# Prompt attention with half transpositions and GpSimd scaling, in an inference step on one Trainium2 core

## The chip, the cores and the metric

The kernel runs on one core of one Trainium2 chip. The core has a matrix engine (TensorE, PE in the profile; its weight loads are PEld), a vector engine (VectorE, DVE), a scalar engine (ScalarE, ACT), GpSimd (POOL) and a queue engine (SyncE, SP) that issues DMAs. Each works through its own list of instructions in order and waits for the others by semaphores. Matrix products go to PSUM, eight banks of 128 partitions by 2 KB; the other data lie in SBUF. The metric is the time of one execution on the device in microseconds, lower being better.

## The reference, cut to what matters

The reference is one inference step of a two-layer decoder, for a prompt of 512 rows and for eight single new rows. Layer 0 is an attention with three branches (compressed, selected and window keys) that gates add up; layer 1 is a state space model; each has an MLP. The change is in layer 0's attention for the prompt:

```python
def nsa_attend(q, q_rot, gates, q_pos, kc, vc, kblk, vblk, kw, vw, kw_pos):
    s_c = einsum('bqkgd,bckd->bkgqc', qg, kc) * scale          # compressed keys
    p_c = masked_softmax(s_c, mask_c);  o_c = einsum(p_c, vc)
    ...
    s_s = einsum('bkgqd... selected blocks') * scale           # selected keys
    p_s = masked_softmax(s_s, mask_s);  o_s = einsum(p_s, v_sel)
    s_w = einsum('bqkgd,blkd->bkgql', qrg, kw) * scale         # window keys
    p_w = masked_softmax(s_w, mask_w);  o_w = einsum(p_w, vw)
    return gk[..., 0, :] * o_c + gk[..., 1, :] * o_s + gk[..., 2, :] * o_w
```

(The einsum lines are shortened.) There are 16 query heads of 64, four key heads, and so four query heads to a key head. With 512 rows the selected blocks are all blocks and the window reaches over all rows, so both branches are a causal softmax over up to 512 keys, each with keys and values of its own.

## The kernel before

The run goes through stages, each a block at whose end all engines meet: the projection, the compression of the keys and values of prompt and cache (`stage_compress`), the attention of the prompt (`stage_prompt_attention`), that of the new rows, the MLPs and the state space layer. The order of all instructions is written out by hand.

The prompt attention is cut into `NU` = 64 units. A unit is one pair of query heads (`hp`, 8), one branch (`kind`, selected or window) and one tile of 128 query rows (`i`); the four tiles of a group come in the order 3, 0, 2, 1, so a unit has 512, 128, 384 or 256 key columns. Two pairs of heads share a key head, which makes 16 units to each of them. For a unit n:

- TensorE makes the scores of both heads (`scores`, L2139), each with 64 rows of the array, into one of two pairs of PSUM banks (0 to 3). It may do so when VectorE has lowered unit n - 2.
- VectorE adds the mask, writes the sum to SBUF (`att_p`) and keeps each row's minimum of the negated scores (L2290, "lowering"), once for each head; ScalarE makes the exponentials and their sums (L2353).
- VectorE takes the reciprocal of the sums (L2299), multiplies it by the gate (L2302) and scales the first head's probabilities (L2304); ScalarE scales the second head's (L2360).
- TensorE transposes the probabilities 128 by 128 (`turn`, L2150), into bank 4 for the first head and bank 5 for the second, three units later (`LAG`); before it does it waits until the unit before has been copied out of that bank. ScalarE copies the first head's (`keep_even`, L2332), VectorE the second's (`keep_odd`, L2232).
- After each group of four units TensorE multiplies the transposed probabilities with the values (`values`, L2166), two units after the last transposition (`LAG_PV` 5), into bank 6 or 7 by turns. After the second group of a pair of heads it adds the compressed branch (L2174), and ScalarE copies the output away (L2372).

Between these stand the steps of the compressed branch, once for each key head: least, subtraction, exponentials, sums, weighing, on VectorE and ScalarE, at set units of the 16, then a transposition by TensorE into bank 7 (`turn_c`, L2183) and ScalarE's copy of it (L2368).

GpSimd clears and fills two small tiles at the start of the stage and then reads 32 page numbers into registers (`read_table`), which it wants in the attention of the new rows. SyncE reads its own and loads the first of their keys. In the compression GpSimd has work only at the beginning (L1904 and `queries_pool`), and TensorE transposes in halves there already (L1951): 64 rows of the array each, the results to two banks.

Of the kernel before, what the change touches and what calls it, by code (L numbers as in the profile page):

```python
# [19 lines left out]
P = 128  # L20
D = 1024
SEQ = 512
# [1804 lines left out]
def stage_compress(c):  # L1827
# [17 lines left out]
    with ExitStack() as mine:  # L1845
# [241 lines left out]
def stage_prompt_attention(c, cache):  # L2087
# [9 lines left out]
    LAG, LAG_PV = 3, 5  # L2097
    PR = 4
# [5 lines left out]
    scored, lowered, exped, recip, weighed = (c.sem(f"att_{x}") for x in ("scored", "lowered", "exped", "recip", "weighed"))  # L2104
    scaled, turned, kept = ([c.sem(f"att_{x}_{par}") for par in ("even", "odd")] for x in ("scaled", "turned", "kept"))
    o_filled, o_kept = c.sem("att_o_filled"), c.sem("att_o_kept")
    with ExitStack() as mine:
# [5 lines left out]
        low = c.buf("att_low", [P, 4, 2], ctx=mine)  # L2113
        tot = c.buf("att_tot", [P, 4, 2], ctx=mine)
# [11 lines left out]

        def unit(n):
            return n // (2 * QT), n // QT % 2, ORDER[n % QT]

        with nc.Block() as block:  # L2130
            @block.tensor
            def _(pe):
                def scores(n):
                    hp, kind, i = unit(n)
                    if n >= 2:
                        pe.wait_ge(lowered, 2 * n - 2)
                    for par in range(2):
                        rows = slice(par * HD, par * HD + HD)
                        mm = nc.tensor.matmul(ps[:, 2 * (n % 2) + par, 0:(i + 1) * P], c.qrT[rows, hp, i * P:(i + 1) * P],  # L2139
                                              kT[rows, kind, hp // 2, 0:(i + 1) * P], start=True, stop=True)  # L2140
# [12 lines left out]
                def values(n):  # L2153
# [10 lines left out]
                    for j in range(QT):  # L2164
                        for par in range(2):
                            mm = nc.tensor.matmul(ps[par * HD:(par + 1) * HD, 6 + hp % 2, j * P:SEQ],  # L2166
                                                  c.kv[:, j, 1 + kind, KVW + h * HD:KVW + (h + 1) * HD],
                                                  pT[:, kind, par, j, j * P:SEQ], start=(kind == 0 and j == 0), stop=False)
                    if kind == 1:
                        if hp % 2 == 0:  # L2170
                            pe.wait_ge(c_kept, h + 1)
                        if hp == 0:
                            pe.wait_ge(v_spread, GRP)
                        mm = nc.tensor.matmul(ps[:, 6 + hp % 2, :], vcz[:, h, hp % 2], pcT[:, h, :], start=False, stop=True)  # L2174
# [36 lines left out]
                for n in range(2, NU + LAG_PV):  # L2211
                    if n < NU:
                        scores(n)
                    if n == LAG:
                        pe.wait_ge(c_masked, 4)
                    if LAG <= n < NU + LAG:
                        turn(n - LAG)
                    if n == QT + 3:
                        pe.wait_ge(c_masked, 2 * NKV)
                    if n % (4 * QT) == 2 * QT + 3 and n < NU:  # L2220
# [5 lines left out]
            def _(dve):  # L2226
                def keep_odd(n):
                    hp, kind, i = unit(n)
                    dve.wait_ge(turned[1], n + 1)
                    if n // QT >= 2:  # L2230
                        dve.wait_ge(o_filled, n // QT - 1)
                    nc.vector.tensor_copy(pT[:, kind, 1, 0:i + 1, i * P:(i + 1) * P],  # L2232
                                          ps[:, 5, 0:(i + 1) * P].rearrange("p (j q) -> p j q", q=P)).then_inc(kept[1], 1)
# [48 lines left out]
                for n in range(NU + LAG):  # L2282
                    if n < NU:
# [3 lines left out]
                        for par in range(2):  # L2287
                            if n >= PR:
                                dve.wait_ge(turned[par], n - PR + 1)
                            nc.vector.tensor_tensor_reduce(pr[:, n % PR, par, 0:w], ps[:, 2 * (n % 2) + par, 0:w], c.causal[:, SEQ - w:SEQ], 1.0,  # L2290
                                                           3e38, ALU.add, ALU.min, low[:, n % 4, par:par + 1]).then_inc(lowered, 1)
                    if n >= LAG:
                        keep_odd(n - LAG)
# [18 lines left out]
                    if n < NU:  # L2312
                        h, r = divmod(n, 4 * QT)
                        if r == QT:
                            least_c(h)
                        if r == QT + 1:
                            lower_c(h)
                        if r == QT + 3:
                            total_c(h)
                        if r == 2 * QT:  # L2320
                            weight_c(h)
                        if r == 2 * QT + 1:
# [3 lines left out]
            def _(act):  # L2326
                def keep_even(n):
                    hp, kind, i = unit(n)
                    act.wait_ge(turned[0], n + 1)
                    if n // QT >= 2:  # L2330
                        act.wait_ge(o_filled, n // QT - 1)
                    nc.scalar.copy(pT[:, kind, 0, 0:i + 1, i * P:(i + 1) * P],  # L2332
                                   ps[:, 4, 0:(i + 1) * P].rearrange("p (j q) -> p j q", q=P)).then_inc(kept[0], 1)
# [11 lines left out]
                for n in range(NU + LAG_PV + 1):  # L2345
                    if LAG <= n < NU + LAG:
                        keep_even(n - LAG)
# [1432 lines left out]
```

## Time and profile before

| | us |
|---|---|
| median of 3 runs (1604.8 to 1608.44) | 1607.97 |
| profiled execution: its time | 1606.71 |
| profiled execution: its span | 1605.1 |
| TensorE busy in the span | 1518.3 |
| VectorE busy | 878.5 |
| ScalarE busy | 443.9 |
| GpSimd busy | 279.9 |

The span runs from the first to the last instruction. The prompt attention lies between 304.9 and 475.8 us of it. A TensorE instruction's end is modelled, and the next may start a little before it; what a step costs in a row of steps is therefore read from start to start.
### The profile page before, as it was taken

How to read it: one execution, taken by the hardware profiler on the slowest of the kernel's cores; microseconds unless marked ns; L12 is line 12 of the kernel's file. 1: busy time of each engine (PE TensorE's matmuls, PEld its weight loads, DVE VectorE, ACT ScalarE, POOL GpSimd, SP SyncE). 2: the span in 40 equal slices, each digit the busy share in tenths (PEclk: the TensorE clock that was granted, in tenths of full speed). 3: DMA queues.
4: the chain of work that ended last, by engine and by line, in shares of the span. 5: the costliest groups of instructions: out<-in, count | busy, mean ns of one | idle time of the engine just before them, and what ended most of it. 6: DMA issues, size and time to landing. Idle time of an engine off the chain costs nothing. (4 is left out here: it accounts for less than half of the span.)

```text
span 1605.1 us, 24391 instructions
## 1 busy us (share of the span) xinstructions
PE 1518.3 (95%) x9007; PEld 1204.7 (75%) x9007; DVE 878.5 (55%) x2029; ACT 443.9 (28%) x1125; POOL 279.9 (17%) x360
## 2 busy tenths in 40 slices
PE   7999998989987799999999999898999999999997
PEld 6844687844445388888888888778888888888886
DVE  2322133588864388655466771683275556766514
ACT  3001133488862025333320000234251111000001
POOL 0000210000015232999200004464000000000000
PEclk9999989999998799999999999999999999999998
DMA  6119246030019862546334421332212123222201
GB/s 197 53 54 262 76 132 192 2 106 1 1 32 340 302 155 79 195 146 218 137 106 138 138 92 60 154 162 82 85 53 105 54 104 106 79 87 97 79 27 53
DMA packets 140120, 182.20 MB, mean 114 GB/s; under 512 B 30826, under 2 KB 99250, under 8 KB 138978
## 3 DMA queue, kind: packets, MB, share of 16 engines
q1 hardware_dynamic: 136194, 170.15, 32.3%
q0 software_dynamic: 3808, 10.49, 1.9%
q8 instruction: 72, 1.18, 0.3%
q14 instruction: 46, 0.38, 0.1%
HBM read 163.49 MB, written 29.69 MB: 120 GB/s over the span
## 5 line engine op out<-in xcount | busy, mean ns | idle before, releaser
L291 PE MATMUL psum<-xT,l_w 128*128 128x260 f32 x384 | 88.2, 392 | 4.5 <-PEq L116 3.4
L945 PE MATMUL psum<-xT,l_w 128*128 128x260 f32 x384 | 88.6, 393 | 2.6 <-PEq L116 2.6
L1639 PE MATMUL psum<-proj_w,xT 128*128 128x512 f32 x192 | 90.7, 606 | 0.0
L291 PEld LDWEIGHTS psum<-xT,l_w 128*128 128x128 f32 x384 | 74.7, 195 | 17.0 <-issue 5.0
L945 PEld LDWEIGHTS psum<-xT,l_w 128*128 128x128 f32 x384 | 75.5, 197 | 15.0 <-issue 2.7
L1966 PE MATMUL psum<-cmp_xt,cmp_w 64*128 64x256 f32 (+2 forms) x640 | 79.3, 394 | 0.3 <-DVE cmp_xt L1893 0.3
L961 PE MATMUL psum<-l_up_t,l_w_sums 128*128 128x260 f32 x336 | 78.2, 382 | 0.0
L2353 ACT ACTIVATE att_p<-att_p,att_low 128x512 f32<-128x512 f32 (+3 forms) x128 | 70.9, 556 | 9.5 <-DVE att_low L2290 9.0
L961 PEld LDWEIGHTS psum<-l_up_t,l_w_sums 128*128 128x128 f32 x336 | 63.8, 190 | 9.8
L2150 PEld LDWEIGHTS psum<-ident,att_p 128*128 128x128 f32 x320 | 34.6, 141 | 46.0 <-issue 39.7
L1966 PEld LDWEIGHTS psum<-cmp_xt,cmp_w 64*128 64x128 f32 x640 | 67.2, 218 | 1.6 <-DVE cmp_xt L1893 0.5
L1173 ACT ACTIVATE l_hidden<-l_tmp 128x260 f32<-128x260 f32 x64 | 26.6, 420 | 144.9 <-DVE l_tmp L1298 144.8
L2150 PE MATMUL psum<-ident,att_p 128*128 128x128 f32 x320 | 52.2, 286 | 14.0 <-DVE att_pT L2232 6.5
L2290 DVE CUSTOM_DVE_ANT_0 att_p<-psum,causal 128x512 f32<-128x512 f32 (+3 forms) x128 | 57.5, 487 | 13.4 <-PE psum L2139 13.4
L307 PE MATMUL psum<-xT,l_w 128*128 128x260 f32 x272 | 62.9, 382 | 0.0
L1604 PE MATMUL psum<-xT,proj_w 128*128 128x260 f32 x256 | 60.0, 394 | 3.1 <-ACT hT L1671 2.8
L961 PE MATMUL psum<-xT,l_w 128*128 128x260 f32 x272 | 62.9, 382 | 0.0
L307 PE MATMUL psum<-l_up_t,l_up_w_sums 128*128 128x260 f32 x264 | 61.4, 382 | 0.0
L961 PE MATMUL psum<-xT,l_w_sums 128*128 128x260 f32 x256 | 60.4, 382 | 0.0
L1604 PEld LDWEIGHTS psum<-xT,proj_w 128*128 128x128 f32 x256 | 50.0, 196 | 11.5 <-ACT hT L1671 2.9
L1639 PEld LDWEIGHTS psum<-proj_w,xT 128*128 128x128 f32 x192 | 33.7, 190 | 33.0 <-issue 32.9
L961 PEld LDWEIGHTS psum<-xT,l_w 128*128 128x128 f32 x272 | 51.7, 190 | 7.9
(549 smaller groups left out, 3176.1 us busy)
## 6 DMA issues: line engine op xcount, KB each, us to landing
l_w<-in_mlp_w SPq DMA_DIRECT2D x16, 2048.0 KB, 8.6
l_w<-in_mlp_w SPq DMA_DIRECT2D x32, 1024.0 KB, 5.2
proj_w<-in_nsa_w_in SPq DMA_DIRECT2D x4, 2048.0 KB, 8.9
cmp_raw<-in_cache_kv_cmp SPq DMA_DIRECT2D x32, 256.0 KB, 3.0
xT<-in_cache_kv_cmp SPq DMA_DIRECT2D x32, 256.0 KB, 2.9
sa_more<-in_cache_kv_sel POOLq DMA_DIRECT2D x52, 128.0 KB, 7.6
sa_more<-in_cache_kv_sel SPq DMA_DIRECT2D x44, 128.0 KB, 8.4
l_w<-in_nsa_w_o SPq DMA_DIRECT2D x2, 2048.0 KB, 12.0
```

The lines of the kernel that those rows point to most:

```text
L291: mm = nc.tensor.matmul(ps[:, n % 8, 0:HALF], w[s][:, k, m * P:(m + 1) * P], src[:, kk, cols(h)], start=(kk == 0), stop=(kk == last))
L307: mm = nc.tensor.matmul(ps[:, bank, 0:HALF], left(k), right(k), start=(fresh and k == 0), stop=(ends and k == KC - 1))
L945: mm = nc.tensor.matmul(ps[:, n % 8, 0:HALF], w[s][:, k, m * P:(m + 1) * P], src[:, kk, cols(h)], start=(kk == 0), stop=(kk == last))
L961: mm = nc.tensor.matmul(ps[:, bank, 0:HALF], left(k), right(k), start=(fresh and k == 0), stop=(ends and k == KC - 1))
L1173: nc.scalar.activation(hid[:, tile, cols(h)], tmp[:, i % 4], ACT.Square).then_inc(hid_done, 1)
L1604: mm = nc.tensor.matmul(ps[:, step % 6, 0:HALF], w[:, j, k, m * P:(m + 1) * P], c.xT[:, k, h * HALF:(h + 1) * HALF], start=(k == 0), stop= ...
L1639: mm = nc.tensor.matmul(ps[:, step % 6, :], c.xT[:, k, t * P:(t + 1) * P], w[:, i % 2, k, :], start=(k == 0), stop=(k == KD - 1))
L1966: mm = nc.tensor.matmul(ps[:, 4 + i % 2 * 2 + z, 0:n], w1[z * HD:(z + 1) * HD, i % 2, t].rearrange("p r e -> p (r e)"), xt[z * HD:(z + 1) ...
L2150: mm = nc.tensor.transpose(ps[:, 4 + par, j * P:(j + 1) * P], pr[:, n % PR, par, j * P:(j + 1) * P], c.ident[:])
L2290: nc.vector.tensor_tensor_reduce(pr[:, n % PR, par, 0:w], ps[:, 2 * (n % 2) + par, 0:w], c.causal[:, SEQ - w:SEQ], 1.0, 3e38, ALU.add, ALU ...
L2353: nc.scalar.activation(pr[:, n % PR, par, 0:w], pr[:, n % PR, par, 0:w], ACT.Exp, scale=-1.0, bias=low[:, n % 4, par:par + 1], accum_out=t ...
```

## The change

Transpositions are done in halves of 64 rows of the probabilities: each makes 64 columns, and the upper and the lower half go to two banks, a pair for even units (3, 4) and one for odd units (5, 6). The copies out are split by half and no longer by head: VectorE copies the first half of both heads, ScalarE the second. A transposition waits until the unit two before it has been copied.

The scores have three banks left (0 to 2), taken in turn by head and not by unit; scores of unit n wait for the lowering of the first head of unit n - 1. The output has one bank, 7, which it shares with the transposed compressed weights.

GpSimd scales both heads, by reciprocal and gate in one operation (L2388 of the changed kernel); VectorE's gate product and both earlier scalings are gone. `LAG` is 4 and `LAG_PV` 6, the buffers of probabilities are 5 instead of 4. The compressed branch's steps stand at earlier units: least and subtraction at units 1 and 2 of the 16 (before 4 and 5), sums and weighing at 4 to 6 (before 7 to 9), its exponentials at 3 (before 6), its transposition and the copy of it at 8 (before 11). GpSimd reads its page numbers in the compression.

```diff
-def stage_compress(c):
+def stage_compress(c, cache):
...
                 queries_pool(pool)
+                cache.read_table(pool, "pool")
...
-    LAG, LAG_PV = 3, 5
-    PR = 4
+    LAG, LAG_PV = 4, 6
+    PR = 5
...
+        def score_bank(n, par):
+            return (2 * n + par) % 3
+
+        def turn_bank(n, z):
+            return 3 + n % 2 * 2 + z
+
+        def turned_back(n, z):
+
+            hp, kind, i = unit(n)
+            src = ps[:, turn_bank(n, z), :].rearrange("p (w j q) -> p w j q", w=2, q=HD)[:, :, 0:i + 1]
+            return pT[:, kind, :, 0:i + 1, i * P + z * HD:i * P + (z + 1) * HD], src
...
-                    if n >= 2:
-                        pe.wait_ge(lowered, 2 * n - 2)
+                    if n >= 1:
+                        pe.wait_ge(lowered, 2 * n - 1)
...
                         pe.wait_ge(scaled[par], n + 1)
-                        if n >= 1:
-                            pe.wait_ge(kept[par], n)
+                        if n >= 2:
+                            pe.wait_ge(kept[par], n - 1)
+                    for par in range(2):
                         for j in range(i + 1):
-                            mm = nc.tensor.transpose(ps[:, 4 + par, j * P:(j + 1) * P], pr[:, n % PR, par, j * P:(j + 1) * P], c.ident[:])
+                            for z in range(2):
+                                rows, at = slice(z * HD, (z + 1) * HD), (par * QT + j) * HD
+                                mm = nc.tensor.transpose(ps[:, turn_bank(n, z), at:at + HD], pr[rows, n % PR, par, j * P:(j + 1) * P],
+                                                         c.ident[rows, rows])
                         mm.then_inc(turned[par], 1)
...
-                        if hp >= 2:
-                            pe.wait_ge(o_kept, hp - 1)
-                        if hp % 2 == 1:
+                        if hp >= 1:
+                            pe.wait_ge(o_kept, hp)
+                        if hp % 2 == 0:
                             pe.wait_ge(c_kept, h + 1)
...
-                            mm = nc.tensor.matmul(ps[par * HD:(par + 1) * HD, 6 + hp % 2, j * P:SEQ],
+                            mm = nc.tensor.matmul(ps[par * HD:(par + 1) * HD, 7, j * P:SEQ],
...
-                    if n % (4 * QT) == 2 * QT + 3 and n < NU:
+                    if n % (4 * QT) == 2 * QT and n < NU:
                         turn_c(n // (4 * QT))
...
-                        nc.vector.reciprocal(tot[:, m % 4], tot[:, m % 4]).then_inc(recip, 1)
-                        dve.wait_ge(recip, m + 1)
-                        gate = c.gates[:, i, :].rearrange("p (h w) -> p h w", w=3)[:, 2 * hp:2 * hp + 2, 1 + kind]
-                        nc.vector.tensor_mul(tot[:, m % 4], tot[:, m % 4], gate).then_inc(weighed, 1)
-                        dve.wait_ge(weighed, m + 1)
-                        nc.vector.tensor_scalar(pr[:, m % PR, 0, 0:w], pr[:, m % PR, 0, 0:w], tot[:, m % 4, 0:1], None, ALU.mult).then_inc(scaled[0], 1)
+                        nc.vector.reciprocal(tot[:, m % PR], tot[:, m % PR]).then_inc(recip, 1)
...
-                        act.wait_ge(weighed, m + 1)
-                        hp, kind, i = unit(m)
-                        w = (i + 1) * P
-                        nc.scalar.mul(pr[:, m % PR, 1, 0:w], pr[:, m % PR, 1, 0:w], tot[:, m % 4, 1:2]).then_inc(scaled[1], 1)
...
-                cache.read_table(pool, "pool")
+                for n in range(NU):
+                    hp, kind, i = unit(n)
+                    w = (i + 1) * P
+                    pool.wait_ge(recip, n + 1)
+                    for par in range(2):
+                        gate = (2 * hp + par) * 3 + 1 + kind
+                        ve.tensor_scalar(pr[:, n % PR, par, 0:w], pr[:, n % PR, par, 0:w], tot[:, n % PR, par:par + 1],
+                                         c.gates[:, i, gate:gate + 1], ALU.mult, ALU.mult).then_inc(scaled[par], 1)
```

On TensorE, around the transposition of the compressed weights of the first key head (L2183) before; L2139 are scores, L2150 transpositions, L2166 value products:

```order
L2139 MATMUL psum<-att_kT,qrT 128x384 x2
L2150 MATMUL psum<-ident,att_p 128x128 x4
L2139 MATMUL psum<-att_kT,qrT 128x256 x2
L2150 MATMUL psum<-ident,att_p 128x128 x8
L2183 MATMUL psum<-ident,qT 128x128 x4
L2139 MATMUL psum<-att_kT,qrT 128x512 x2
L2150 MATMUL psum<-ident,att_p 128x128 x2
L2166 MATMUL psum<-att_pT,kv 64x512 x2
```

And the same place of the changed kernel, where these are L2199, L2153, L2167 and L2184:

```order
L2153 MATMUL psum<-att_kT,qrT 128x512 x2
L2167 MATMUL psum<-ident,att_p 128x64 x16
L2199 MATMUL psum<-ident,qT 128x128 x4
L2153 MATMUL psum<-att_kT,qrT 128x128 x2
L2167 MATMUL psum<-ident,att_p 128x64 x4
L2184 MATMUL psum<-att_pT,kv 64x512 x2
L2184 MATMUL psum<-att_pT,kv 64x384 x2
```

The transposition has moved from behind the 256-column unit's scores to behind the 512-column unit's, each transposition of probabilities has become two of 64 columns, and between the compressed weights and the value products there is now one small unit.

On VectorE, around the weighing of the compressed branch (L2254) before; L2290 are lowerings with the reads of their accumulators, L2232 the copies out:

```order
L2232 COPY att_pT<-psum 128x3x128
L2299 RECIPROCAL att_tot<-att_tot 128x2
L2302 TENSOR_TENSOR att_tot<-att_tot,gates 128x2
L2304 TENSOR_SCALAR att_p<-att_p,att_tot 128x512
L2254 TENSOR_TENSOR qT<-qT,attc_tot 128x512
L2290 ISA att_p,att_low<-psum,causal 128x384
L2290 ISA att_low 128x1
```

And the same place of the changed kernel, where these are L2267, L2303 and L2246:

```order
L2303 ISA att_p,att_low<-psum,causal 128x384
L2303 ISA att_low 128x1
L2246 COPY att_pT<-psum 128x2x3x64
L2310 RECIPROCAL att_tot<-att_tot 128x2
L2267 TENSOR_TENSOR qT<-qT,attc_tot 128x512
L2303 ISA att_p,att_low<-psum,causal 128x256
L2303 ISA att_low 128x1
```

The gate product and the scaling are gone from between the reciprocal and the weighing, and the weighing stands ahead of the 256-column unit's lowerings instead of the 384-column unit's.

## Rows read from the trace of the kernel before

**Rows 1.** Busy by stretch: length, PE, PEld, DVE, ACT, POOL, clock, DMA, GB/s.

```profile
304.90:475.81 170.91, 155.58 (x944) 86.62 (x944) 140.90 (x560) 139.58 (x413) 1.77 (x4) 0.98 0.08 26
...
341.38:379.50 38.12, 35.64 (x218) 18.65 (x217) 33.17 (x137) 32.89 (x101) 0.00 (x0) 1.00 0.07 24
...
417.68:455.80 38.12, 35.65 (x218) 18.67 (x217) 33.16 (x137) 32.89 (x101) 0.00 (x0) 1.00 0.00 1
...
320.00:330.00 10.00, 7.30 (x34) 3.63 (x33) 9.69 (x39) 8.00 (x25) 0.00 (x0) 0.83 0.31 93
```

**Rows 2.** Waits, 341.38 to 455.8: us, times, longest.

```profile
PE psum L2150 <- DVE att_pT L2232: 3.7, 9, 0.8
```

**Rows 3.** TensorE in order of time: start, us, instruction.

```profile
383.23 1.12 PE L2174 MATMUL psum<-qT,attc_vcz 128*128 128x512 f32 x2
...
384.28 0.49 PE L2139 MATMUL psum<-att_kT,qrT 64*128 64x128 f32 x4
...
389.08 1.13 PE L2139 MATMUL psum<-att_kT,qrT 64*128 64x512 f32 x4
...
390.14 0.44 PE L2150 MATMUL psum<-ident,att_p 128*128 128x128 f32 x2
...
390.58 2.38 PE L2166 MATMUL psum<-att_pT,kv 128*64 128x512 f32 x16
...
392.88 0.49 PE L2139 MATMUL psum<-att_kT,qrT 64*128 64x128 f32 x4
...
393.31 0.88 PE L2150 MATMUL psum<-ident,att_p 128*128 128x128 f32 x6
...
394.11 0.92 PE L2139 MATMUL psum<-att_kT,qrT 64*128 64x384 f32 x4
...
417.15 0.60 PE L2183 MATMUL psum<-ident,qT 128*128 128x128 f32 x4
```

**Rows 4.** All engines in order of time, from 384 us.

```profile
384.82 0.29 DVE L2290 CUSTOM_DVE_ANT_0 att_p<-psum,causal 128x128 f32<-128x128 f32 x1 [1.79 <-PE psum L2139]
...
385.25 0.08 DVE L2290 DVE_READ_ACCUMULATOR2_ANT att_low<- 128x1 f32 x1
...
385.51 0.30 PEld L2139 LDWEIGHTS psum<-att_kT,qrT 64*128 64x128 f32 x4 [0.17 <-DVE att_low L2290]
```

**Rows 5.** By shape, 304.9 to 470: busy us, mean ns, idle before.

```profile
L2290 DVE CUSTOM_DVE_ANT_0 att_p<-psum,causal 128x512 f32<-128x512 f32 x32 | 20.8, 686 | 1.9 <-PE psum L2139 1.9
...
L2290 DVE CUSTOM_DVE_ANT_0 att_p<-psum,causal 128x384 f32<-128x384 f32 x32 | 16.5, 552 | 0.0
...
L2290 DVE CUSTOM_DVE_ANT_0 att_p<-psum,causal 128x256 f32<-128x256 f32 x32 | 12.2, 419 | 0.0
...
L2232 DVE COPY att_pT<-psum 128x384 f32<-128x384 f32 x15 | 8.3, 556 | 2.8 <-PE psum L2150 2.8
...
L2299 DVE RECIPROCAL att_tot<-att_tot 128x2 f32<-128x2 f32 x64 | 10.0, 156 | 1.1 <-ACT att_p L2353 1.1
...
L2280 DVE TENSOR_TENSOR qT<-qT,attc_low 128x512 f32<-128x512 f32 x4 | 2.7, 686 | 0.0
...
L2353 ACT ACTIVATE att_p<-att_p,att_low 128x512 f32<-128x512 f32 x32 | 22.8, 716 | 4.4 <-DVE att_low L2290 4.3
...
L2368 ACT COPY qT<-psum 128x512 f32<-128x512 f32 x4 | 2.3, 567 | 0.0
```

**Rows 6.** TensorE in the compression, in order of time.

```profile
285.48 0.66 PE L1951 MATMUL psum<-ident,cmp_raw 64*128 64x64 f32 x15
```

**Rows 7.** GpSimd by line and shape, whole span.

```profile
L2378 POOL MEMSET attc_vcz<- 128x1024 f32 x1 | 1.0, 956 | 0.0
...
L2377 POOL MEMSET attc_kcz<- 128x256 f32 x1 | 0.3, 311 | 97.7 <-POOLq L1901 97.7
...
L3220 POOL TENSOR_TENSOR sd_m<-sd_m,sd_tmp 128x576 f32<-128x576 f32 x8 | 13.1, 1638 | 0.6
```

**Rows 8.** VectorE by line and shape, 600 to 700, GpSimd working.

```profile
L659 DVE TENSOR_TENSOR l_up_w_sums<-l_up_w_sums,l_w 128x512 f32<-128x512 f32 x4 | 5.9, 1466 | 0.3
```

More of the change, by code:

```diff
@@ L2103, in stage_prompt_attention @@
         c.sem(f"attc_{x}") for x in ("scored", "masked", "least", "subbed", "exped", "link", "weight", "scaled", "turned", "kept"))
-    scored, lowered, exped, recip, weighed = (c.sem(f"att_{x}") for x in ("scored", "lowered", "exped", "recip", "weighed"))
-    scaled, turned, kept = ([c.sem(f"att_{x}_{par}") for par in ("even", "odd")] for x in ("scaled", "turned", "kept"))
+    scored, lowered, exped, recip = (c.sem(f"att_{x}") for x in ("scored", "lowered", "exped", "recip"))
+    scaled, turned = ([c.sem(f"att_{x}_{par}") for par in ("even", "odd")] for x in ("scaled", "turned"))
+    kept = [c.sem(f"att_kept_{half}") for half in ("first", "second")]
     o_filled, o_kept = c.sem("att_o_filled"), c.sem("att_o_kept")
@@ L2226, in _, with keep_first @@
             def _(dve):
-                def keep_odd(n):
-                    hp, kind, i = unit(n)
+                def keep_first(n):
                     dve.wait_ge(turned[1], n + 1)
+                    dst, src = turned_back(n, 0)
                     if n // QT >= 2:
                         dve.wait_ge(o_filled, n // QT - 1)
-                    nc.vector.tensor_copy(pT[:, kind, 1, 0:i + 1, i * P:(i + 1) * P],
-                                          ps[:, 5, 0:(i + 1) * P].rearrange("p (j q) -> p j q", q=P)).then_inc(kept[1], 1)
+                    nc.vector.tensor_copy(dst, src).then_inc(kept[0], 1)
                 def total_c(h):
@@ L2313, in _ @@
                         h, r = divmod(n, 4 * QT)
+                        if r == 1:
+                            least_c(h)
+                        if r == 2:
+                            lower_c(h)
                         if r == QT:
-                            least_c(h)
+                            total_c(h)
                         if r == QT + 1:
[L2317 to L2320, printed above, removed]
                             weight_c(h)
-                        if r == 2 * QT + 1:
+                        if r == QT + 2:
                             weigh_c(h)
@@ L2326, in _, with keep_second @@
             def _(act):
-                def keep_even(n):
-                    hp, kind, i = unit(n)
-                    act.wait_ge(turned[0], n + 1)
+                def keep_second(n):
+                    act.wait_ge(turned[1], n + 1)
+                    dst, src = turned_back(n, 1)
                     if n // QT >= 2:
                         act.wait_ge(o_filled, n // QT - 1)
-                    nc.scalar.copy(pT[:, kind, 0, 0:i + 1, i * P:(i + 1) * P],
-                                   ps[:, 4, 0:(i + 1) * P].rearrange("p (j q) -> p j q", q=P)).then_inc(kept[0], 1)
+                    nc.scalar.copy(dst, src).then_inc(kept[1], 1)
                 for n in range(4):
@@ L2353, in _ @@
                             nc.scalar.activation(pr[:, n % PR, par, 0:w], pr[:, n % PR, par, 0:w], ACT.Exp, scale=-1.0,
-                                                 bias=low[:, n % 4, par:par + 1], accum_out=tot[:, n % 4, par:par + 1]).then_inc(exped, 1)
-                    if 1 <= n <= NU:
-                        m = n - 1
-                        act.wait_ge(weighed, m + 1)
-                        hp, kind, i = unit(m)
-                        w = (i + 1) * P
-                        nc.scalar.mul(pr[:, m % PR, 1, 0:w], pr[:, m % PR, 1, 0:w], tot[:, m % 4, 1:2]).then_inc(scaled[1], 1)
-                    if n % (4 * QT) == QT + 2 and n < NU:
+                                                 bias=low[:, n % PR, par:par + 1], accum_out=tot[:, n % PR, par:par + 1]).then_inc(exped, 1)
+                    if n % (4 * QT) == QT - 1 and n < NU:
                         h = n // (4 * QT)
@@ L2364, in _ @@
                         nc.scalar.activation(sc[:, h], sc[:, h], ACT.Exp, scale=-1.0).then_inc(c_exped, 1)
-                    if n % (4 * QT) == 2 * QT + 3 and n < NU:
+                    if n % (4 * QT) == 2 * QT and n < NU:
                         h = n // (4 * QT)
@@ L2371, in _ @@
                         act.wait_ge(o_filled, 2 * (hp + 1))
-                        nc.scalar.copy(c.oT[:, hp, 0:SEQ], ps[:, 6 + hp % 2, :]).then_inc(o_kept, 1)
+                        nc.scalar.copy(c.oT[:, hp, 0:SEQ], ps[:, 7, :]).then_inc(o_kept, 1)
             @block.gpsimd
```

24 lines of the change are left out of this document (10 added, 14 removed).

## The prediction

> **What bounds the kernel now.** I read the chain of waits first, then the stage by busy time, then one period of it in order of time. The chain lies almost wholly in later stages; since a block's end holds all engines back, what the prompt attention gains or loses is gained or lost by the run. The stage lasts 170.91 us [rows 1] and from its thirteenth unit on repeats every 16 units: two such periods take 38.12 us each and the one between them 417.68 - 379.50 = 38.18, with TensorE busy 35.64 of 38.12, VectorE 33.17 and ScalarE 32.89. No engine is far behind another. TensorE is the fullest, and among the waits between engines those that it shows ahead of transpositions end with a copy out of PSUM: nine times in the three periods with VectorE's, 3.7 us in all [rows 2].
>
> I call the units of one group of four, by width, A (512), B (128), C (384), D (256). TensorE's prices are starts to next starts in [rows 3]: scores of A 390.14 - 389.08 = 1.06 us and of B 393.31 - 392.88 = 0.43 (until their result is out: 1.13, 0.49, and 0.92 for C); the 16 value products 392.88 - 390.58 = 2.30; the product with the compressed values, in every second group, 384.28 - 383.23 = 1.05. A transposition of 128 rows costs (0.88 - 0.44)/4 = 0.11 us.
>
> **The change, part by part.**
>
> *Scaling.* VectorE loses per group the gate product and the scaling of one head, ScalarE the scaling of the other. That shortens two engines which end few waits. GpSimd gets 128 operations, 2,560 columns per group. No row has this operation on GpSimd. Bounds: a fill, 0.96 us for 1,024 columns, so 2.4 us per group; a two-input product, 1.64 us for 576 [rows 7], so 7.3. Both are under the 8.2 to 9.3 us that a group will take (below), and a scaled unit is wanted three units later; I take 7.3, the dear end, and it costs nothing. If it were over 9.3, it would be the bound. The Trainium skill, GPSIMD Engine Reference, section "Engine selection", speaks against the move: elementwise work belongs on VectorE, since GpSimd is about half as fast with two inputs; its section 3.1 has 512 elements in 769 ns, by which the group would be an estimated 3.8 us and the sum the same.
>
> *Half transpositions.* In the compression, 15 of them take 0.66 us [rows 6], 0.044 each. A period has 80 full ones now (8.8 us) and 160 halves then (7.0 us): 1.8 us less TensorE work. With 0.14 us of hand-over (394.11 - 393.31 = 0.80 for six full ones, less 6 x 0.11), A's 16 halves are 0.84 us, B's four 0.32 to 0.36 (two full ones 0.44 before); I take 0.36. The copy out has as many columns as before, so I leave its time. With two pairs of banks a transposition no longer waits for the copy just before it, so the waits of [rows 2] go.
>
> *Three score banks.* This pays for the pairs, and here I expect the gain to go. Before, scores waited for the lowering (scores plus mask, with its minimum) two units back; now for the first head of the unit just before. So between two units' scores lies: scores out, 0.05 us to VectorE (384.28 + 0.49 to 384.82), the lowering, 0.18 us back (385.25 + 0.08 to 385.51) [rows 3, 4]. With lowerings of 0.69, 0.55, 0.42 and 0.29 [rows 4, 5]:
> A to B: 1.13 + 0.05 + 0.69 + 0.18 = 2.05 us; TensorE itself needs 1.06 + 0.84 = 1.90.
> B to C: TensorE binds, 0.43 + 0.36 + 2.30 = 3.09, or 4.14 with the compressed product.
> C to D: 0.92 + 0.05 + 0.55 + 0.18 = 1.70.
> D to A: VectorE is late. In C it begins at 0.97, and two lowerings (0.47 each, since the accumulator's read, 0.08 of the 0.55 [rows 4], lies under the next instruction), the copy (0.48) and the reciprocal (0.16) end at 2.55 [rows 5]; D's first lowering and the way back make 2.55 + 0.42 + 0.18 = 3.15 after C's start, so 1.45 after D's.
> Groups: 8.29 and 9.34 us. Two of each make 35.26 against 38.14. So far a gain of 2.9 us per period.
>
> *The compressed scores' steps.* They are moved earlier. The subtraction of the least and the weighing now stand on VectorE behind C's reciprocal, ahead of D's lowering, that is in the chain just walked: 2 x 0.69 [rows 5] = 1.38. The others fall in A and B, where VectorE has over a microsecond to spare before C's scores. In unit A of the third of the four groups that share a key head TensorE turns the compressed weights (0.53 us, 417.15 to the period's start at 417.68 [rows 1, 3]): 1.90 + 0.53 = 2.43, 0.38 more than 2.05. Their bank is now the value products' own, so these wait for ScalarE's copy, which stands behind A's copy and both exponentials: 1.90, then 0.25 until the last transposition is out (0.44 less two at 0.11, and the way), 0.47 for the copy, 2 x 0.715, then 0.57 [rows 5] (the first copy has the same shape, less 0.1 under the next instruction) and the way back, taken as VectorE's 0.18: 4.80. TensorE would be there at 2.43 + 0.43 + 0.36 = 3.22. It stands 1.58 us, with C's scores queued behind the waiting products, and VectorE and ScalarE in turn wait for those. The period: 35.26 + 1.38 + 0.38 + 1.58 = 38.60 against 38.14, so +0.46, over three periods +1.4 us.
>
> *Ends.* At the start the pipe fills one unit deeper and two compressed steps come earlier, but the missing scaling shortens VectorE's first rounds. TensorE idles there and had a clock of 0.83 between 320 and 330 us [rows 1], the 1.2 GHz level for a third of it; more gaps keep it there longer. Bounds -1 and +3 us, I take +1, near to no change. At the end no scores stand in the way, and the last transpositions are short and need no VectorE scaling: of the 475.81 - 455.80 = 20.0 us that follow [rows 1], bounds -3 and 0; I take -1.5. The output bank is freed three units before it is wanted, so that costs nothing; if ScalarE's copy were late, it would be TensorE's wait again. GpSimd's 32 page numbers are read while it waits for the compression to end, 97.7 us of idle now [rows 7]: nothing, unless they took longer than that. They no longer stand ahead of its scaling.
>
> *Sum.* +1.4 + 1 - 1.5 = +0.9 us on 1606.71, the profiled execution's own time, 1607.6; that execution is 1.26 us under the median of the runs, so 1608.9 beside the median. I predict 1609 us: no change.
>
> **Rivals.**
>
> *Faster: TensorE keeps its pace.* If the lowerings come sooner than in my chain, since VectorE has less to do, only TensorE's own work is left: (38.12 - 35.64 + 1.8) x 4 = 17 us less, 1591. For it: what VectorE and ScalarE lose stands today in the same queues as the lowerings and exponentials. Against: none of it stands between a lowering and the scores that it now releases, and the wait for ScalarE's copy stays. Half of it is likelier: 1599.
>
> *Slower: GpSimd and VectorE block each other.* A VectorE sum of two SBUF tensors, 128x512, takes 0.69 us here and 1.47 in the stretch where GpSimd works [rows 5, 8]. Where GpSimd is still scaling when the subtraction or the weighing comes, each is 0.78 us later, in the chain: 8 x 0.78 = 6.2 us, 1615; with the whole start bound 1617. It decides from the point where two scalings of A outlast the time from their go (about 4.3 us after A's start, when the exponentials, ended at 1.90 + 0.25 + 0.47 + 1.43 = 4.05, have had their reciprocal) to VectorE's step (2.05 + 3.09 + 2.55 = 7.7): 1.7 us each. By the two-input row a 512-wide one takes 1.5, so I hold it possible, not likely. The Trainium skill, SBUF — State Buffer, section "Who interferes with whom", makes this an exclusive lock that whichever began first holds for its whole instruction, and only against a VectorE instruction with two SBUF inputs (or one in a two-port mode), so that the lowerings, with one input from PSUM, would go free. By that rule the rival stays at 1615.
>
> *The change does not do what it says*: the halves might run one behind the other. At half of 0.11 us each, A would need 1.06 + 16 x 0.055 + 0.14 = 2.08 us of TensorE, 0.03 over its chain, and B 0.04 more, about 1 us in all: 1610, inside the forecast's case, because the chain and not TensorE sets the step.
>
> **How the numbers follow.** About 0.3%, 4.8 us, is what a measurement of this kernel can tell from no change. Chances: my forecast, whose bounds are 1607.97 -+ 4.8, 1603 to 1613, 0.48; the faster rival, 1591 to 1603, 0.26; the slower, 1613 to 1619, 0.26. These are the chances of no change, faster and slower too. The range, 1597 to 1618, leaves out the far end of the faster case and a little at the top.
>
> **What would show it.** Right: periods of 38 to 39 us with TensorE busy clearly less than 35 of them; TensorE's scores released by VectorE's lowering in A, C and D, and a wait of about 1.5 us before the value products once in 16 units; GpSimd busy under 80% of the stage. Wrong: periods near 35 us (the chain overlaps better), GpSimd's scaling as the last releaser of transpositions, lowerings longer than 0.69 us (a lock after all), or a stage end that moves by over 5 us.

## The result, and the profile after

The changed kernel takes 1601.41 us (median of 12 runs, 1595.28 to 1608.68) where the kernel before takes 1606.92 (12 runs beside them): ratio 0.9956, 95% interval 0.9936 to 0.9976. It is faster, by about 7 us in the ratio; the forecast was no change. The profiled execution took 1604.14 us, its span 1602.0.

Busy time by stretch in the changed kernel, with the columns of [rows 1]: first from the first scores to the first product of the next stage, then two periods of 16 units:

```profile
312.88:468.64 155.76, 126.70 (x1217) 75.47 (x1217) 102.43 (x424) 106.23 (x343) 79.81 (x128) 0.97 0.09 28
342.70:378.61 35.91, 29.49 (x296) 17.42 (x297) 24.98 (x105) 25.52 (x86) 19.90 (x33) 1.00 0.05 16
...
414.51:450.42 35.91, 29.48 (x297) 17.42 (x297) 24.99 (x105) 25.53 (x86) 19.92 (x33) 1.00 0.00 1
```

The period is 35.91 us, not the 38.60 of the forecast and not the 38.12 of before [rows 1]. No engine is near full: TensorE works 29.5 us of it, VectorE 25.0, ScalarE 25.5, GpSimd 19.9. The whole stretch took 164.07 us before, so it is 8.3 us shorter. TensorE in order of time (start, us, instruction, and in brackets the idle time before it with what ended it):

```profile
378.61 1.13 PE L2153 MATMUL psum<-att_kT,qrT 64*128 64x512 f32 x4 [0.40 <-DVE att_low L2303]
379.57 0.66 PE L2167 MATMUL psum<-ident,att_p 64*128 64x64 f32 x16
380.54 0.49 PE L2153 MATMUL psum<-att_kT,qrT 64*128 64x128 f32 x4 [0.31 <-DVE att_low L2303]
380.87 0.28 PE L2167 MATMUL psum<-ident,att_p 64*128 64x64 f32 x4
381.08 2.37 PE L2184 MATMUL psum<-att_pT,kv 128*64 128x512 f32 x16
...
384.44 0.92 PE L2153 MATMUL psum<-att_kT,qrT 64*128 64x384 f32 x4
...
386.03 0.70 PE L2153 MATMUL psum<-att_kT,qrT 64*128 64x256 f32 x4 [0.30 <-DVE att_low L2303]
...
387.38 1.13 PE L2153 MATMUL psum<-att_kT,qrT 64*128 64x512 f32 x4 [0.40 <-DVE att_low L2303]
```

The chain of the forecast is there: the scores that follow A, C and D wait for VectorE's minimum of that unit, and the value products cover the wait after B. But each link is shorter than forecast: A to B 380.54 - 378.61 = 1.93 us, B to C (with the compressed product) 3.90, C to D 1.59, D to A 1.35.

Of the 8.3 us, the profiled span kept 3.1. The stretch began 0.8 us later, and the attention of the new rows took 84.1 us instead of 79.7, with TensorE at the 1.2 GHz level for some 10 of its last 18 us (granted clock 0.50 from 534.8 to 544 us). Its 64 products there, first in the changed kernel, then in a later run (x_stall) of nearly the same kernel:

```profile
541.30 5.41 PE L2700 MATMUL psum<-sa_more,sa_kT 128*16 128x256 f32 x64
```

```profile
539.22 3.65 PE L2700 MATMUL psum<-sa_more,sa_kT 128*16 128x256 f32 x64
```

Such stretches come and go: the same stage took 79.9 us in that run. Every run lists its mean granted clock, and time follows it. Of all recorded runs, those at 0.975 or more are 37 of 83 of the kernel before, with a median of 1605.5 us, and 6 of 19 of the changed one, with 1595.5. So the stretch's gain does reach the end.

### The profile page after: what moved, and what is told of

The parts are those of the page before. It is cut to its first block and busy times, and to the rows that moved or that the text cites. A ratio compares the mean times of both kernels' runs of the same rounds, so it can differ in the third digit from the quotient of the medians.

```text
span 1602.0 us, 24962 instructions
## 1 busy us (share of the span) xinstructions
PE 1496.5 (93%) x9327; PEld 1195.4 (75%) x9327; DVE 845.8 (53%) x1901; ACT 414.4 (26%) x1061; POOL 360.3 (22%) x488
## 5 line engine op out<-in xcount | busy, mean ns | idle before, releaser
L2388 POOL TENSOR_SCALAR att_p<-att_p,att_tot,gates 128x512 f32<-128x512 f32 (+3 forms) x128 | 79.8, 635 | 75.0 <-DVE att_tot L2310 75.0
L2303 DVE CUSTOM_DVE_ANT_0 att_p<-psum,causal 128x512 f32<-128x512 f32 (+3 forms) x128 | 57.3, 484 | 45.0 <-PE psum L2153 44.9
L2153 PE MATMUL psum<-att_kT,qrT 64*128 64x512 f32 (+3 forms) x256 | 54.7, 505 | 21.7 <-DVE att_low L2303 21.7
L1967 PE MATMUL psum<-cmp_xt,cmp_w 64*128 64x256 f32 (+2 forms) x640 | 74.1, 371 | 0.4 <-DVE cmp_xt L1893 0.4
L1967 PEld LDWEIGHTS psum<-cmp_xt,cmp_w 64*128 64x128 f32 x640 | 61.7, 195 | 1.7 <-DVE cmp_xt L1893 0.5
L1639 PEld LDWEIGHTS psum<-proj_w,xT 128*128 128x128 f32 x192 | 34.6, 196 | 34.4 <-issue 34.4
```

Source lines behind the costliest of these rows:

```text
L1639: mm = nc.tensor.matmul(ps[:, step % 6, :], c.xT[:, k, t * P:(t + 1) * P], w[:, i % 2, k, :], start=(k == 0), stop=(k == KD - 1))
L1967: mm = nc.tensor.matmul(ps[:, 4 + i % 2 * 2 + z, 0:n], w1[z * HD:(z + 1) * HD, i % 2, t].rearrange("p r e -> p (r e)"), xt[z * HD:(z + 1) ...
L2153: mm = nc.tensor.matmul(ps[:, score_bank(n, par), 0:(i + 1) * P], c.qrT[rows, hp, i * P:(i + 1) * P], kT[rows, kind, hp // 2, 0:(i + 1) * ...
L2388: ve.tensor_scalar(pr[:, n % PR, par, 0:w], pr[:, n % PR, par, 0:w], tot[:, n % PR, par:par + 1], c.gates[:, i, gate:gate + 1], ALU.mult, ...
```

## The experiments

Periods are given from stretches at full clock (x_twice has none: 0.72). In x_scale and x_one two of the three periods, in x_banks one, hold a fall to the 1.2 GHz level and are 1.0 to 1.7 us longer. The edits are shown shortened. Theory 1 is at first that the chain now sets the period and that TensorE's shorter work let it.

**One part undone at a time.** x_whole, whole transpositions:

```diff
-  for z in range(2): transpose(ps[:, turn_bank(n, z), at:at + HD], pr[rows, ...], ident[rows, rows])
+  transpose(ps[:, turn_bank(n, par), j * P:(j + 1) * P], pr[:, n % PR, par, j * P:(j + 1) * P], ident)
```

> The changed kernel with one part undone: the weights are transposed in whole tiles of 128 rows again (80 transpositions per period of 16 units instead of 160 halves); banks, lags and GpSimd's scaling stay. Theory 1 (TensorE's own time between two score products came down): a unit of 512 columns then keeps TensorE for 0.96 us of scores and about 1.2 to 1.4 us of eight transpositions, more than the 1.93 us that the link takes in the changed kernel, and a unit of 384 likewise; +0.3 to +0.6 us per group of four units, so 37 to 38.3 us per period instead of 35.9 and 1606 to 1612 us in all. Rival (the gain came from VectorE and ScalarE, which lost 6 and 4.5 us of work per period): the period stays at 35.9 and the time at 1599 to 1603 us.

Measured: 1607.18 us, ratio 1.000 (0.9967 to 1.0033), as the kernel before. One period, and TensorE in it:

```profile
387.48:425.11 37.63, 35.06 (x217) 18.73 (x216) 24.84 (x105) 25.36 (x85) 19.86 (x33) 1.00 0.01 1
```

```profile
387.48 1.13 PE L2153 MATMUL psum<-att_kT,qrT 64*128 64x512 f32 x4
388.54 1.09 PE L2165 MATMUL psum<-ident,att_p 128*128 128x128 f32 x8
389.56 0.49 PE L2153 MATMUL psum<-att_kT,qrT 64*128 64x128 f32 x4
```

No wait is left in the rows: TensorE itself needs 2.08 us from A to B, more than the chain's 1.93. Halves bring it under the chain. They save twice: 16 halves take 0.66 us, eight whole tiles 1.09, and the transpositions start 0.96 instead of 1.06 us after A's scores.

x_scale, scaling and gate product back on VectorE and ScalarE:

```diff
+  nc.vector.tensor_mul(tot[:, m % PR], tot[:, m % PR], gate)
+  nc.vector.tensor_scalar(pr[..., 0, 0:w], pr[..., 0, 0:w], tot[:, m % PR, 0:1], None, ALU.mult)
+  nc.scalar.mul(pr[..., 1, 0:w], pr[..., 1, 0:w], tot[:, m % PR, 1:2])
```

> The changed kernel with the other part undone: the weights are scaled by VectorE (first head) and ScalarE (second head) again, with the product with the gate on VectorE, as in the kernel before; halves, banks and lags stay. Theory 1 (TensorE's own time): VectorE and ScalarE return to 31 us of work in a period of 36, and the lowering of a unit sometimes finds VectorE busy with a scaling, but most of the gain stays: 1601 to 1606 us. Rival (VectorE's and ScalarE's load set the period before): the period goes back to about 38 us and the time to 1606 to 1611 us.

Measured: 1615.87 us, ratio 1.0054 (1.0022 to 1.0086), 38.85 us per period. That is above both expectations, nearest to the rival's, but not for its reason, since VectorE is idle for 5.9 us of the period. It is the place of the work that counts. TensorE's scores of A, and VectorE ahead of A's lowering:

```profile
384.39 1.13 PE L2153 MATMUL psum<-att_kT,qrT 64*128 64x512 f32 x4 [0.93 <-DVE att_low L2303]
```

```profile
385.32 0.42 DVE L2317 TENSOR_SCALAR att_p<-att_p,att_tot 128x384 f32<-128x384 f32 x1
385.66 0.69 DVE L2303 CUSTOM_DVE_ANT_0 att_p<-psum,causal 128x512 f32<-128x512 f32 x1
```

The scores were out at 385.52; the lowering waits for the end of a scaling, and A to B takes 386.41 - 384.39 = 2.02 us, D to A 1.88.

x_four, the score banks of before:

```diff
-  score_bank = (2 * n + par) % 3;   pe.wait_ge(lowered, 2 * n - 1)
+  score_bank = 2 * (n % 2) + par;   pe.wait_ge(lowered, 2 * n - 2)
-  turn_bank = 3 + n % 2 * 2 + z
+  turn_bank = 4 + (2 * n + z) % 3
-  pe.wait_ge(kept[0], n - 1);   pe.wait_ge(kept[1], n - 1)
+  pe.wait_ge(kept[0], n);   pe.wait_ge(kept[1], n - 1)
```

> The changed kernel with four banks for scores (two units deep, as before) and the three others in rotation for the two halves of the transposed weights, so that scores wait for the unit before the last instead of for the first head of the last one. Theory 1 (the links scores, lowering, scores set the period now: TensorE waits 4.9 us of 35.9 for the row minimum): these waits go, TensorE is left with its 29.5 us and new waits for the copies of the halves; the period falls to 32.5 to 35 us and the time to 1589 to 1599 us. Rival (VectorE's and ScalarE's load, or the new rotation of the turned halves, takes the place of these waits): the period stays within 0.5 us of 35.9, 1599 to 1604 us.

Measured: 1612.35 us, ratio 1.0014 (0.9983 to 1.0045), 38.14 us per period: Theory 1's number fails, and so does the rival's (within 0.5 us of 35.9), though the second reason that it gives holds. The waits for the minimum go, and waits for VectorE's copies take their place (7.7 us in ten waits); TensorE, and the VectorE copy that it waits for:

```profile
401.18 0.34 PE L2169 MATMUL psum<-ident,att_p 64*128 64x64 f32 x4 [1.33 <-DVE att_pT L2248]
```

```profile
400.35 0.69 DVE L2248 COPY att_pT<-psum 128x512 f32<-128x512 f32 x1
```

The copy stands behind both lowerings of A. With one and a half pairs of banks for transposed tiles the chain runs scores, two lowerings, copy, transposition: longer than the one it replaced.

**One part alone.** x_table (the page numbers), x_banks (`x_whole` and `x_scale` together) and x_pool (GpSimd's scaling with the banks of before):

> The kernel before with one part of the change alone: GpSimd reads its page numbers at the end of the compression's queries instead of at the start of the prompt attention. Both theories: nothing waits for GpSimd there in the kernel before, and no more than 1 us moves: 1605 to 1609 us, the same as the kernel before. If the reads were what made the kernel faster, it would be 1600 to 1603 us.

> The changed kernel without the halves and without GpSimd's scaling: three banks for scores, two pairs for whole transposed tiles, lags of 4 and 6, and VectorE and ScalarE scale as in the kernel before. Theory 1 (in that order of banks a unit's scores wait for VectorE's lowering, which now stands behind VectorE's scaling, and TensorE has 5 us more of whole transpositions): slower than either undone alone, 40.5 to 43 us per period, 1617 to 1628 us. Rival (the banks alone already give a gain, and the other two parts add to it): below 38.1 us per period, under 1606 us.

> GpSimd's scaling almost alone: four banks for scores and one pair for whole transposed tiles as in the kernel before, lags of 4 and 6. Theory 1 (with one pair of banks for the transposed tiles TensorE waits for VectorE's copy, which stands behind the lowering of the next scores; GpSimd's help shortens neither): 37.5 to 38.7 us per period, as before, 1604 to 1612 us. Rival (VectorE's and ScalarE's load set the period before, and GpSimd takes it away): 36 us per period or less, 1597 to 1602 us.

Measured: 1608.37 us, ratio 1.0002 (0.9973 to 1.0032); 1620.93, ratio 1.0065 (1.0045 to 1.0085), 40.18 us per period, just under Theory 1's bound; 1617.51, ratio 1.0043 (1.0025 to 1.0061), 39.33 us per period, 0.6 over its bound. The page numbers move nothing measurable. Neither the three score banks nor GpSimd's scaling gains alone:

| period, us | scaling on VectorE, ScalarE | on GpSimd |
|---|---|---|
| banks of before, whole tiles | 38.12 (before) | 39.33 |
| three score banks, whole tiles | 40.18 | 37.63 |
| three score banks, halves | 38.85 | 35.91 |

The kernel before differs from the other five in more than its cell says: these have the lags, the one output bank and the compressed steps' order of after, and with them the wait for ScalarE's copy, 1.27 us in x_pool's period. Without it x_pool would be at 38.1, an estimate from these two numbers: no gain, but no loss either. The lags and the fifth buffer were not undone alone.

**The chain and what stands in it.** x_pair waits for both heads' lowerings (`lowered, 2 * n`):

> The changed kernel with one number changed: the scores of a unit wait until both heads of the unit before are lowered, not the first alone. Theory 1 (the links scores, lowering, scores set the period wherever TensorE has no value product): after a unit of 512, 384 or 256 the second head's lowering (0.61, 0.48 and 0.33 us from start to start) comes into the link, after one of 128 the value product covers it; 1.42 us per group, 5.7 per period, 41.6 instead of 35.9, some 1622 to 1628 us in all. Rival (TensorE's, VectorE's and ScalarE's own work sets the period and the waits shown are only slack): below 1 us per period, 1600 to 1605 us.

Measured: 1617.92 us, ratio 1.0068 (1.0022 to 1.0115), 39.86 us per period, +3.95 of the 5.7 expected. TensorE's scores of B and D there:

```profile
384.82 0.49 PE L2153 MATMUL psum<-att_kT,qrT 64*128 64x128 f32 x4 [0.92 <-DVE att_low L2303]
...
390.78 0.70 PE L2153 MATMUL psum<-att_kT,qrT 64*128 64x256 f32 x4 [0.78 <-DVE att_low L2303]
```

A to B grew by 0.61 and C to D by 0.47, as expected, B to C by nothing; D to A by 0.23, not 0.33, and less where the subtraction or the stall stands beside it. The rival falls: the waits are the path.

x_stall (`turn_c` and ScalarE's copy at `n % 16 == QT + 3`, not `2 * QT`) and x_slot (also `lower_c` at r == 1, `weigh_c` at r == 5):

> The changed kernel with the compressed weights transposed and copied one unit earlier (TensorE's turn_c and ScalarE's copy of it at the eighth unit of 16 instead of at the ninth), so that ScalarE's copy is done before the value product that waits for it. Theory 1 (the 1.56 us stall of TensorE is on the path, once per period): the group with it falls from 4.40 to 2.84 us in its second link, the period from 35.9 to 34.3 us, four of them give 6 us: 1594 to 1597 us beside 1601 for the changed kernel. Rival (the stall only stands in for a wait for VectorE or ScalarE that comes later): the period stays above 35.3 us.

> As the run before, and VectorE's subtraction and weighing of the compressed scores moved from the units of 384 to the units of 128, where TensorE has a value product of 2.3 us to cover them. Theory 1: the link from the unit of 256 to the next unit of 512 falls from 1.94 to 1.35 us in two groups of four, 1.2 us per period: about 33.1 us per period, 1589 to 1593 us. Rival (the link after the unit of 128 has no room for 2 us of VectorE's): the period is no shorter than with the earlier copy alone (34.3) or longer.

Measured: 1595.19 us, ratio 0.991 (0.9883 to 0.9937), 34.79 us per period: the fourth group of a period fell from 9.47 to 7.71 us, but the third rose from 9.36 to 10.01. x_slot: 1593.85, ratio 0.9939 (0.9898 to 0.998), 34.76 us: the move brought nothing. TensorE, ScalarE and VectorE in x_slot:

```profile
363.92 0.63 PE L2199 MATMUL psum<-ident,qT 128*128 128x128 f32 x4 [1.08 <-ACT xT L2368]
```

```profile
363.21 0.57 ACT L2368 COPY xT<-psum 128x512 f32<-128x512 f32 x1
```

```profile
386.13 1.23 DVE L2293 TENSOR_TENSOR qT<-qT,attc_low 128x512 f32<-128x512 f32 x1
```

The compressed transposition now waits for ScalarE to empty the output bank, and the subtraction, which took 0.67 us in the changed kernel, takes 1.23 while GpSimd scales a tile of 512. That is the forecast's slower rival on a small scale. By the Trainium skill, SBUF — State Buffer, section "Who interferes with whom", the two engines share a port pair as an exclusive lock, which a VectorE instruction with two SBUF inputs needs too. The trace agrees: GpSimd's two scalings of 512 columns ran from 385.29 to 386.82 us, and the subtraction, begun at 386.13, ended 0.54 us after them.

x_best mends both: ScalarE's output copy ahead of its exponentials, and the subtraction of the next head at r == 13, in a link of 3.90 us.

> The changed kernel with the compressed heads' work put where the trace shows room: the earlier copy of x_stall; ScalarE's copy of a finished output ahead of the exponentials of its unit instead of behind them (x_stall's and x_slot's third group waits 1.08 us for it); VectorE's subtraction and weighing only in the units of 128 whose link has a compressed product too (3.90 us long, where x_slot's subtraction lay in a link of 2.84 and ran out of it), the subtraction of a head therefore half a period earlier. Theory 1: the four groups of a period take 8.77, 7.72, 8.98 and 7.71 us, 33.2 in all instead of 35.9, 11 us over four periods: 1586 to 1591 us. Rival (VectorE's operations run into GpSimd's scalings again, 1.23 us instead of 0.67, and the links stay as long): 34.1 to 34.8 us per period, 1591 to 1596 us.

Measured: 1585.25 us (1584.12 to 1587.97), ratio 0.9845 (0.9811 to 0.988). Its period:

```profile
373.98:407.04 33.06, 29.41 (x297) 17.21 (x297) 25.71 (x105) 25.26 (x86) 20.17 (x33) 1.00 0.01 2
```

The groups take 8.76, 7.71, 8.88 and 7.71 us, within 0.1 of those expected, and the time lies just under the expected 1586. This version beats both kernels.

**GpSimd's scaling.** x_twice multiplies by the reciprocal and by the gate in two operations; x_one leaves the gate product to VectorE; x_imm is x_one with a second operation, times 1.0:

```diff
-  ve.tensor_scalar(pr, pr, tot, gate, ALU.mult, ALU.mult)
+  ve.tensor_scalar(pr, pr, tot, None, ALU.mult); ve.tensor_scalar(pr, pr, gate, None, ALU.mult)   # x_twice
+  ve.tensor_scalar(pr, pr, tot, None, ALU.mult)                                                   # x_one
+  ve.tensor_scalar(pr, pr, tot, 1.0, ALU.mult, ALU.mult)                                          # x_imm
```

> The changed kernel with twice the scaling on GpSimd: it multiplies by the reciprocal and then, in an operation of its own, by the gate (256 scalings instead of 128, 773 to 545 ns each). Theory 1 (GpSimd has room: 20 us of work in a period of 35.9): its work becomes 40.6 us and then sets the period: 40.5 to 42 us, 1620 to 1628 us. Rival (VectorE and GpSimd hold each other up well before that, so VectorE's lowerings, 0.69 us, get longer too): above 43 us, over 1630 us. If the hidden work were less than it looks because of what it does to VectorE, the lowerings would show it.

> The changed kernel with the scaling on GpSimd by one column of factors: VectorE multiplies the reciprocal by the gate first (a product of 2 columns, as in the kernel before), and GpSimd scales by that. Theory 1 (the form with one factor takes 1.56, 1.25, 0.93 and 0.61 us, as in the run that scaled twice): 8.7 us of GpSimd's work per group, and some 0.1 us between units, of 8.98 us on average; GpSimd becomes the bound or nearly so, 36 to 38 us per period instead of 35.9, 1601 to 1610 us. Rival (the twofold run's scalings were long only because two of them on the same tile followed each other): 0.55 to 0.77 us again, the period within 0.4 us of 35.9, 1596 to 1602 us.

> As x_one, but GpSimd's scaling has a second operation, a multiplication by the constant 1.0. Theory 1 (the second operation makes the short form): 0.55 to 0.77 us each and a period of 35.9. Rival (the second column of factors, or only pairs of columns, make it short): 0.6 to 1.6 us each as with one factor, and x_one's period.

Measured: 1748.65 us, ratio 1.085 (1.081 to 1.089), 72.41 us per period; 1604.51, ratio 0.9964 (0.9936 to 0.9992), 36.95 us per period; 1608.1, ratio 0.9994 (0.996 to 1.0029), 36.84. GpSimd's group of 512 columns (count, busy us, mean ns, idle before) in the changed kernel, x_one and x_imm:

```profile
L2388 POOL TENSOR_SCALAR att_p<-att_p,att_tot,gates 128x512 f32<-128x512 f32 x24 | 18.3, 773 | 1.3 <-DVE att_tot L2310 1.3
```

```profile
L2391 POOL TENSOR_SCALAR att_p<-att_p,att_tot 128x512 f32<-128x512 f32 x24 | 37.3, 1564 | 0.0
```

```profile
L2391 POOL TENSOR_SCALAR att_p<-att_p,att_tot 128x512 f32<-128x512 f32 x24 | 16.3, 692 | 4.2 <-DVE att_tot L2314 3.5
```

The second operation makes it short, not the second column. x_twice therefore had 3.5 times the changed kernel's work on GpSimd and lay far above Theory 1's number: GpSimd, 69.4 of 72.4 us, was the bound. The rival's number, over 43 us, does not bear its reason out: the lowerings still took 0.69 us. Yet x_one, with 34.6 us of GpSimd in 36.95, is only 0.1 us per period over x_imm. What both lose against 35.91 is the gate product on VectorE:

```profile
356.28 0.16 DVE L2314 TENSOR_TENSOR att_tot<-att_tot,gates 128x2 f32<-128x2 f32 x1
356.40 0.42 DVE L2303 CUSTOM_DVE_ANT_0 att_p<-psum,causal 128x256 f32<-128x256 f32 x1
```

It stands ahead of D's lowering, in the link from D to A, and each group is 0.21 to 0.26 us longer.

**The stage behind.** x_again, the changed kernel once more:

> The changed kernel as it is, a second profiled execution, to see where the gain of its prompt attention (8.3 us from the first scores to the first product of the next stage) goes. If the attention of the new rows gave part of it back by chance (TensorE at the 1.2 GHz level in its last 18 us, after which the stage took 84.1 us where four other kernels show 79.5 to 82.5): this time 79.5 to 82.5 us there, and a profiled time of 1597 to 1602 us. If it gives it back whenever it starts earlier, because its loads bound it: 83 to 85 us again. The prompt attention itself 155.5 to 156 us by either.

Measured: 1596.3 us, ratio 0.993 (0.9909 to 0.995). The attention of the new rows took 83.1 us again, although it began at 475.5 us, as late as in the kernel before (476.1); in x_stall, which began it at 469.0, it took 79.9. So an early begin is not the cause. Why TensorE falls to 1.2 GHz at its end in some executions (x_imm too, 83.2) stays open. What stood ahead of it can be seen: right before the stage's last run of products (L2700 in the changed kernel) TensorE was idle for 2.68 us in the changed kernel, 1.98 here, 1.77 in x_imm and 1.57 in x_slot, and the granted clock fell to the 1.2 GHz level during these products in all four. In x_banks it was idle for 1.70 us there and the clock held; in the other eleven profiled executions it was idle for at most 0.42, and none fell. The profile does not name what it waited for. The profiled execution took 1605.6 us, over both numbers, and its prompt attention 159.0, 3 more than expected, all in its start (33.1 us to the thirteenth unit, not 29.8); the periods were 35.9.

## Why the prediction was wrong

The forecast was no change, and the kernel became faster. That 1601.4 us lies within 1597 to 1618 is no merit of the sum: the range took in half of the faster rival's span, while the forecast's own bounds were 1603 to 1613, and the stretch became 8.3 us shorter where the sum had about 1 us more. The sign of "periods near 35 us" came at 35.9, but not because the chain overlaps better: its links cost less.

- **What bounds it** held: the chain through the first head's lowering sets the pace, as x_pair shows, and GpSimd ends almost no wait.
- **The way back, 0.18 us, failed.** It was read in [rows 4] from VectorE's read at 385.25 to the weight load at 385.51. That was no wait for this read: in the kernel before C's scores wait for two units back, and TensorE was still transposing:

```profile
384.70 0.88 PE L2150 MATMUL psum<-ident,att_p 128*128 128x128 f32 x6
```

  From these six tiles to the scores it is 0.81 us, and 0.80 where no wait is shown [rows 3]. Where scores do wait for the read, in the changed kernel:

```profile
380.40 0.08 DVE L2303 DVE_READ_ACCUMULATOR2_ANT att_low<- 128x1 f32 x1
...
380.54 0.30 PEld L2153 LDWEIGHTS psum<-att_kT,qrT 64*128 64x128 f32 x4 [0.45 <-DVE att_low L2303]
```

  That is 0.06 us from its end. Three links of a group are 0.10 to 0.12 us shorter for it: 0.33 per group, 1.3 of the 2.7 us that the period was forecast too long.
- **The hand-over to the halves failed** in B to C, where TensorE binds: 0.33 us of scores and 0.21 of halves, not 0.43 and 0.36: 0.25 per group, 1.0 per period. Prices read from whole tiles had been put on halves.
- **The compressed scores' steps**: the mechanism was right, the size nearly: subtraction and weighing 0.59 us each, not 0.69; turning the compressed weights 0.21, not 0.38. The stall for ScalarE's copy was forecast at 1.58 us and is 4.40 - 2.84 = 1.56:

```profile
372.71 0.57 ACT L2367 COPY qT<-psum 128x512 f32<-128x512 f32 x1
...
373.37 2.37 PE L2184 MATMUL psum<-att_pT,kv 128*64 128x512 f32 x16 [1.48 <-issue]
```

  Here "issue" stands for a wait whose releaser the profile does not name; x_stall shows that it was this copy. With these the terms add up to the 2.7 us: 1.3 + 1.0 + 0.2 (subtraction and weighing) + 0.2 (turning).
- **Ends**: +0.5 at the start (forecast +1) and -2.1 at the end (-1.5), both within bounds. The start was lucky: in x_again, the same kernel, it took 33.1 us at a mean clock of 0.71, against 29.8 at 0.83, which is 3.8 more than before and over the bound of 3. So the stage's 8.3 us are 6.7 from three periods, where +1.4 was forecast, and 1.6 from the ends.
- **GpSimd hidden** held, on a price of 5.1 us per group instead of the 7.3 taken. In the changed kernel the slower rival's collision met only small operations (VectorE's minimum of 128x16 takes 0.52 us on average, 0.17 before; the subtraction 0.67). x_one shows that 1.56 us per scaling would have stayed hidden as well at full clock. The gate product, which the forecast called a relief of an engine that ends few waits, would stand in the chain: 1.0 us per period (x_one, x_imm). The forecast's sum had it out of the chain already, so no term is off by it.
- **The faster rival** was right in the sign; its mechanism, TensorE's own work alone, was not reached: 29.5 us of 35.9.

## What to carry to other kernels

Price a chain between engines link by link from rows in which that very wait ends last: 0.1 us too much in each of 36 links and 0.25 in 12 others, over three periods, turned a gain into no change. Parts of a change that shorten different queues may each gain nothing alone and yet gain together, so they are judged together. When a chain is the bound, look at what stands ahead of its instructions in each engine's order, however small: moving four such steps was worth another 2.85 us per period.

## What was not expected of the hardware

- GpSimd scales 512 columns by one factor in 1,564 ns and by two, or by one and a constant, in 773 and 692. The Trainium skill, GPSIMD Engine Reference, section 3.1, has 769 ns for a tight loop over 512 elements: the first form is twice that here.
- Half transpositions of a 64x64 block start 0.1 us sooner after scores than whole ones (0.96 against 1.06 us).
- VectorE's minimum of a 128x16 tile with a constant takes 0.63 us beside GpSimd's scalings (x_slot), 0.17 in the kernel before, where GpSimd was idle.
